# One hybrid decoder layer on eight cores: five edits to the order of small work and loads around TensorE

### What does this kernel compute?

```python
def _layer(x, c, pool_buf, lru_buf, lru_h, ffn_buf, start, ...):
    ada = (jax.nn.silu(c) @ w_ada + b_ada)[:, None, :]              # (B, 1, 6D)
    shift1, scale1, gate1, shift2, scale2, gate2 = jnp.split(ada, N_ADA, axis=-1)
    h = rmsnorm(x, g_pre1) * (1.0 + scale1) + shift1
    z = h @ w_in                                                      # (B, T, IN_WIDTH)
    u_pool, u_lru, g_pool, g_lru = jnp.split(
        z, [POOL_WIDTH, POOL_WIDTH + LRU_WIDTH, POOL_WIDTH + LRU_WIDTH + D_MODEL], axis=-1)
    y_pool, new_pool = pool_mix(pool_buf, u_pool, start, w_pool_grp, pool_scale)
    xc, new_lru_buf = causal_dwconv(lru_buf, u_lru, w_lru_conv, b_lru_conv)
    y_lru, new_h = rglru(lru_h, xc, w_rg, b_rg, w_ig, b_ig, lru_lambda)
    merged = jax.nn.sigmoid(g_pool) * (y_pool @ w_pool_up) + jax.nn.sigmoid(g_lru) * (y_lru @ w_lru_up)
    x = x + gate1 * rmsnorm(merged @ w_out, g_post1)
    h = rmsnorm(x, g_pre2) * (1.0 + scale2) + shift2
    up = h @ w_ffn_up                                                 # (B, T, 2*D_FF)
    upc, new_ffn_buf = causal_dwconv(ffn_buf, up, w_ffn_conv, b_ffn_conv)
    gt, val = jnp.split(upc, 2, axis=-1)
    f = jax.nn.gelu(gt, approximate=True) * val
    x = x + gate2 * rmsnorm(f @ w_ffn_down, g_post2)
    return x, new_pool, new_lru_buf, new_h, new_ffn_buf
```

### What was edited?

Conditioning loads: from unit 2 on, S1A asks for the next conditioning tile ahead of the gate weights, and `ada_step` takes it. Each round of `lru` now has one conditioning item, and the first two rounds of the merge have three. The own tokens' `h` (`h_main`): chunks 1 and 3 are computed a stage earlier in `front`, 4 and 5 after the first S1A, 6 and 7 after the first P1. Pool: the copies of the pool state's rows are emitted later (`E2`), and the evictions of the group 3 wait for the last reader of the rows instead of for the scans. Norm steps: two for each chunk of the output projection's second half up to chunk 8, then three, where there were three and two in turn; the halo of `h2` is masked in one operation and not in 16. A small Ln is issued ahead of the output projection and of the last down projection.

```diff
--- before.py
+++ after.py
@@ -324,6 +324,10 @@
         self.release(b, nb, [t])
         return self.A(r, r, AF.Exp, scale=-0.5, after=[t])
 
+    def table_early(self, after):
+
+        self.A(self.fix[:, 0, 0:1], self.ones[:, 0:1], AF.Ln, after=after)
+
 
     def build(self):
         nc = self.nc
@@ -377,9 +381,9 @@
         return nc
 
 
-    def ada_item(self, m, i, bank):
+    def ada_item(self, m, i, bank, loaded=None):
         cv = self.cvec
-        w, wt, wi = self.wload(self.w_ada, m * 8 + i)
+        w, wt, wi = loaded or self.wload(self.w_ada, m * 8 + i)
         tok = None
         for j in range(2):
             for k in range(DK):
@@ -542,12 +546,13 @@
         z0(4)
         h_prev(5)
         h_main(0)
+        h_main(1)
         normed(range(6, 11), xm, N, tr, t_nm)
         ada_pair(6)
         z0(5)
         h_prev(6)
-        h_main(1)
         h_main(2)
+        h_main(3)
         normed(range(11, DK), xm, N, tr, t_nm)
         ada_pair(7)
         z0(6)
@@ -557,14 +562,17 @@
         self.z0_wi = 3
         self.w_rot = 4
         self.t_front_u = [P.cur("act"), P.cur("dve")]
-        self.h_left = lambda: [h_main(i) for i in range(3, 8)]
+        self.h_main = h_main
         self.ada_queue = [(m, i) for m in (2, 3, 4, 5) for i in range(8)]
 
-    def front_end(self):
+    def front_end(self, part):
+
 
         P = self.P
-        self.h_left()
-        self.t_h15 = self.A(self.h15[:, :, 0:15], self.hp[:, :, NP - 15:NP], AF.Copy, after=self.t_hp[DK - 1])
+        for i in ((4, 5), (6, 7))[part]:
+            self.h_main(i)
+        if part:
+            self.t_h15 = self.A(self.h15[:, :, 0:15], self.hp[:, :, NP - 15:NP], AF.Copy, after=self.t_hp[DK - 1])
         self.t_front = [P.cur("act"), P.cur("dve")]
 
     def ada_step(self, cnt=1):
@@ -572,13 +580,19 @@
             if self.ada_queue:
                 m, i = self.ada_queue.pop(0)
                 self.ada_flip ^= 1
-                self.ada_item(m, i, 6 + self.ada_flip)
+                self.ada_item(m, i, 6 + self.ada_flip, self.ada_loaded.pop(0) if self.ada_loaded else None)
+
+    def ada_ask(self):
+
+        m, i = self.ada_queue[0]
+        self.ada_loaded.append(self.wload(self.w_ada, m * 8 + i))
 
 
     def lru(self):
         P = self.P
         cv = self.cvec
         self.ada_flip = 0
+        self.ada_loaded = []
         U = self.f32v(O_U, 2, SU)
         xc = [self.f32v(O_XC + s * 2 * 4 * SN, 2, SN) for s in range(2)]
         xcb = [self.bfv(O_XCB + s * 2 * 2 * SN, 2, SN) for s in range(2)]
@@ -611,6 +625,8 @@
             d = info[i]
             if i + 1 < 16:
                 w_next.append(self.wload(self.w_in, 4 + units[i + 1][1]))
+            if i > 1:
+                self.ada_ask()
             wg, wgt, wgi = self.wsm_load(blk)
             if i == 0:
                 jobs = self.z0_jobs
@@ -751,10 +767,11 @@
 
         self.t_ylru = []
         S1A(0)
-        self.front_end()
+        self.front_end(0)
         S1B(0)
         S1A(1)
         P1(0)
+        self.front_end(1)
         S1B(1)
         for i in range(16):
             P2(i)
@@ -765,9 +782,9 @@
                 if i + 2 == 7:
                     info[7]["pe_u"] = P.cur("pe")
             if i == 14:
-                self.pool_first(info[14]["fin"] + [info[14]["pe_g"], info[15]["xcb"], u_out[0]])
+                self.pool_first(info[14]["fin"], [info[14]["tuu"], info[14]["pe_g"], info[15]["xcb"], u_out[0]])
             if i + 1 < 16:
-                self.ada_step(2 if i < 2 else 1)
+                self.ada_step()
                 P1(i + 1)
             if i + 2 < 16:
                 S1B(i + 2)
@@ -779,7 +796,7 @@
         self.store(self.o_lh_s, self.sth[:], self.t_lru)
 
 
-    def pool_first(self, half_free):
+    def pool_first(self, half_free, rows_free):
 
 
         P = self.P
@@ -825,16 +842,21 @@
                 b, tok, hb, th = z[g][c]
                 u = U[s][c]
                 us = u[:, PR:PU].rearrange("p (s t) -> p s t", s=SEQS)
-                free = [u_done.get(g), half_free if g == 3 else self.t_lru]
+                free = [u_done.get(g), rows_free if g == 3 else self.t_lru]
                 e0 = self.A(u[:, 0:15], self.ap_ps(hb, 15), AF.Copy, after=[th] + free)
                 self.release(hb, 1, [e0])
                 e1 = self.A(u[:, 15:PR], self.ap_ps(b, NPR), AF.Copy, after=[tok] + free)
                 e2 = self.A(us[:, :, 15:23], self.ap_ps(b, NSAMP, NPR).rearrange("p (s t) -> p s t", s=SEQS), AF.Copy,
                             after=[tok] + free)
                 self.release(b, 3, [e1, e2])
-                e3 = self.A(us[:, :, 0:15], stp[:, ch], AF.Copy, after=free + [t_stp])
-                ev.append([e0, e1, e2, e3])
+                ev.append([e0, e1, e2])
             return ev
+
+        def E2(g, ev):
+            for c in range(2):
+                us = U[(g + 1) % 2][c][:, PR:PU].rearrange("p (s t) -> p s t", s=SEQS)
+                free = [u_done.get(g), rows_free if g == 3 else self.t_lru]
+                ev[c].append(self.A(us[:, :, 0:15], stp[:, 2 * g + c], AF.Copy, after=free + [t_stp]))
 
         def W(g, ev):
             s = (g + 1) % 2
@@ -884,14 +906,18 @@
 
         def rest():
             Z(2)
+            E2(3, ev3)
             dt3 = W(3, ev3)
             ev2 = E(2)
+            E2(2, ev2)
             Z(1)
             ev1 = E(1)
+            E2(1, ev1)
             G(3, dt3)
             dt2 = W(2, ev2)
             Z(0)
             ev0 = E(0)
+            E2(0, ev0)
             G(2, dt2)
             dt1 = W(1, ev1)
             self.merge_first()
@@ -938,7 +964,7 @@
         for q in range(8):
             tg = dict(self.merge_gates) if q == 0 else self.gates(20 + q, 2, prev)
             tg.update(self.gates(12 + q, 0, prev))
-            self.ada_step(2)
+            self.ada_step(3 if q < 2 else 2)
             for (wten, kch, opnd, t_op, bi) in ((self.w_lup, 16, y_lru, self.t_ylru, 2),
                                                 (self.w_pup, 8, y_pool, self.t_ypool, 0)):
                 wsl, wt, wi = self.wload(wten, q, kch)
@@ -1108,10 +1134,12 @@
                     v = samp3(o[:, k, npr:n])
                     t2 = self.Vtt(v, v, modb(4, k), ALU.mult, [t1, self.t_mod[3], self.t_mod[4]])
                     ts.append(self.Vtt(samp3(h2[:, k, npr:n]), v, modb(3, k), ALU.add, [t2]))
-                if H["halo"]:
-                    hh = h2[:, k, 0:HALO]
-                    ts.append(self.Vts(hh, hh, self.sel[:, 0:1], None, ALU.mult, after=ts))
                 h2t[k] = ts
+                if H["halo"] and k == DK - 1:
+                    hh = h2[:, :, 0:HALO]
+                    t = self.Vts(hh, hh, self.sel[:, 0:1], None, ALU.mult, after=ts)
+                    for c in range(DK):
+                        h2t[c].append(t)
 
             for k in range(DK):
                 t1s.append(self.Vtt(o[:, k, 0:n], o[:, k, 0:n], r, ALU.mult, [tr, H["x1_out"][k]]))
@@ -1269,9 +1297,10 @@
             halves["A"]["t_y"] = outs
 
         none = iter(())
+        self.table_early([P.cur("act")])
         outproj("A", Ring([0, 2]), 6, none, lambda ch: 0)
         nA = norm("A", 4)
-        outproj("B", Ring([0, 2]), 6, nA, lambda ch: 3 - ch % 2)
+        outproj("B", Ring([0, 2]), 6, nA, lambda ch: 2 if ch < 9 else 3)
         for _ in nA:
             pass
         nB = norm("B", 6)
```

### What does the profiler show before the change?

The page is one execution under the profiler, slowest core; times in us unless marked ns, Lnnn a source line. Parts: engine busy times, 40 slices in busy tenths (PEclk is TensorE's granted clock), DMA queues, the critical chain, the costliest instruction groups (busy, mean ns, idle before and its releaser), DMA issues.

```text
span 2498.9 us, 42199 instructions; the slowest of 8 cores (2483.8 to 2498.9 us)
## 1 busy us (share of the span) xinstructions
PE 2229.4 (89%) x16896; PEld 1138.0 (46%) x16896; DVE 1070.9 (43%) x2210; ACT 915.5 (37%) x1230; POOL 147.2 (6%) x281
## 2 busy tenths in 40 slices
PE   2456588897899999999899999999999999999995
PEld 0122244443445555555345555555555555555552
DVE  0356497995621111111236666541004765663003
ACT  2446487885310000002354454441114444442101
POOL 0000000000000000000000000000000000000000
PEclk8668799998999999999999999999999999999997
DMA  9994565555355555557878976679767997668972
GB/s 225 248 166 69 97 113 98 94 97 100 60 110 93 100 103 93 101 105 153 184 154 170 188 144 132 133 136 182 133 128 144 194 175 136 136 135 162 199 132 93
DMA packets 61968, 338.43 MB, mean 135 GB/s; under 512 B 7504, under 2 KB 8016, under 8 KB 28240
## 3 DMA queue, kind: packets, MB, share of 16 engines
q0 software_dynamic: 39888, 273.17, 61.8%
q1 hardware_dynamic: 21888, 62.56, 7.6%
HBM read 586.69 MB, written 22.17 MB: 244 GB/s over the span
## 4 chain that ended last, share of the span: by engine, by line
PE 76%; DMA 8%; ACT 7%; DVE 6%; issue 3%; another core or an unknown queue 0%; SPq 0%; DVEq 0%; POOL 0%; ACTq 0%; POOLq 0%
PE ps_all L253 76%; ACT sb_R L230 5%; DMA sb_w<-w_ada 4%; DVE sb_R L233 3%; DVE sb_R L236 2%; DMA sb_R<-xp 2%; DMA sb_R<-x1s 2%; ACT L230 1%; DVE sb_R L256 0%; DMA sb_R<-st_pool 0%; ACT sb_rstd L230 0%; DVE sb_R L247 0%; DVE sb_stl L236 0%; DVEq L145 0%
## 5 line engine op out<-in xcount | busy, mean ns | idle before, releaser
L253 PE MATMUL ps_all<-sb_R,sb_w 128*128 128x512 bf16 (+4 forms) x14592 | 2055.1, 302 | 16.0 <-ACT sb_R L230 15.5
L253 PEld LDWEIGHTS ps_all<-sb_R,sb_w 128*128 128x128 bf16 x14592 | 1039.6, 98 | 1013.5 <-issue 48.1
L230 ACT ACTIVATE sb_R<-ps_all 128x128 f32<-128x128 f32 (+6 forms) x416 | 213.2, 545 | 661.9 <-PE ps_all L253 591.3
L236 DVE SCALAR_TENSOR_TENSOR sb_R<-sb_R,sb_cvec 128x450 f32<-128x450 f32 (+3 forms) x576 | 379.4, 705 | 26.2 <-ACT sb_R L230 14.6
L233 DVE TENSOR_TENSOR sb_R<-sb_R 128x577 bf16<-128x577 f32 (+9 forms) x148 | 166.1, 1122 | 175.6 <-ACT sb_R L230 146.4
L230 ACT ACTIVATE sb_R<-sb_R 128x578 f32<-128x578 f32 (+9 forms) x216 | 207.5, 980 | 86.9 <-DMA sb_R<-xp 44.8
L230 ACT ACTIVATE sb_wsm<-ps_all 128x577 bf16<-128x577 f32 (+1 forms) x64 | 41.9, 655 | 443.7 <-PE ps_all L253 443.5
L230 ACT ACTIVATE sb_R<-ps_all,sb_cvec 128x577 f32<-128x577 f32 (+4 forms) x184 | 170.3, 925 | 22.1 <-DVE sb_R L233 15.6
L243 DVE TENSOR_SCALAR sb_mod<-ps_all,sb_cvec 128x17 f32<-128x17 f32 x96 | 18.2, 231 | 350.5 <-PE ps_all L253 349.8
L233 DVE TENSOR_TENSOR sb_R<-sb_R,sb_mod 128x128 f32<-128x128 f32 x96 | 27.9, 291 | 301.1 <-ACT sb_R L230 297.7
L253 PE MATMUL ps_all<-sb_sl,sb_w 128*128 128x17 bf16 x1536 | 45.8, 172 | 94.2 <-DMA sb_w<-w_ada 58.0
(11 more groups left out here) (56 smaller groups left out, 696.5 us busy)
## 6 DMA issues: line engine op xcount, KB each, us to landing
sb_w<-w_ffn_up POOLq DMA_DIRECT2D x96, 1024.0 KB, 10.0
sb_w<-w_ada POOLq DMA_DIRECT2D x48, 1024.0 KB, 9.9
sb_w<-w_ffn_down POOLq DMA_DIRECT2D x48, 1024.0 KB, 9.8
sb_w<-w_in POOLq DMA_DIRECT2D x36, 1024.0 KB, 11.8
sb_w<-w_out POOLq DMA_DIRECT2D x16, 1024.0 KB, 9.7
sb_R<-xm SPq DMA_DIRECT2D x4, 2312.0 KB, 91.4
sb_R<-xp SPq DMA_DIRECT2D x4, 2048.0 KB, 43.2
sb_w<-w_lru_up POOLq DMA_DIRECT2D x8, 1024.0 KB, 7.7
```

What stands on the lines that cost most here:

```text
L230: return self.P.op("act", lambda e: e.activation(out=out, in_=in_, func=func, **kw), after)
L236: return self.P.op("dve", lambda e: e.scalar_tensor_tensor(out=out, in0=in0, scalar=scalar, in1=in1, op0=op0, op1=op1), after)
L253: return self.P.op("pe", lambda e: e.matmul(out, lhsT=lhsT, rhs=rhs, start=start, stop=stop), after, signal)
```

### How fast was the old version?

| | |
|---|---|
| median of 3 runs | 2496.94 us (2496.76 to 2498.63) |
| profiled execution | 2500.47 us, span 2498.9 us |
| spans of the eight cores | 2483.8 to 2498.9 us |
| TensorE busy | 2229.4 us, 89% of the span |
| VectorE, ScalarE busy | 1070.9 us, 915.5 us |
| the chain that ended last | TensorE 76%, DMA 8%, ScalarE 7%, VectorE 6% |
| TensorE busy, 0 to 125 / 125 to 250 / 250 to 375 us | 42.3 / 75.3 / 88.5 us |
| the same, 500 to 625 / 1125 to 1250 / 1250 to 1375 us | 104.6 / 112.0 / 119.9 us |
| the same, 750 to 1125 us, the merge among it | 375 of 375 us |

### What happened to the run time?

Run time went down by 0.9%.

The changed kernel took 2476.4 us (median of three runs, 2471.48 to 2477.86) against 2497.78 us before, a ratio of 0.991 with a 95% interval of 0.9895 to 0.9925; it is 21 us faster. A fourth run, 2769.4 us with one die at a granted clock near 0.84, is left out, as are such runs of the experiments.

The account below looks back on a forecast made before the run. TensorE, busy 89% of the span, bounds the kernel; only its idle time before the gapless stretch from 750 us and in the norm can be won. 2497 - 32 - 10 - 8 - 2 + 14 = 2459, stated as 2460 us, range 2446 to 2475.

Parts of the forecast that it names:

- the spread of h: Recurrent units: moved h chunks shorten a wait by about 7 us; unit 1's gates start near 233 us instead of 236.6.
- the merge term: First two merge rounds: a third item delays the w_lru_up tile's load, 7 us twice, 14 us lost.
- about 32 us gained: Recurrent units: conditioning waits go, h moves; unit 3's gates start near 275 us instead of 306.7, about 32 us gained.
- the even period that was forecast from the start: Recurrent units: with one conditioning item per round, asked for early, units repeat every 20.66 us from the start.
- 10 forecast: Pool: the conditioning item's 11.08 us bank wait ends as its eviction no longer stands behind the state's load; 10 us gained.
- 8 forecast: Norm: waits like the 1.80 us one and three slow projection chunks; each chunk's first wait stays, about 8 us gained.
- The early Ln: Ln issued ahead of the output and last down projections: the two together give 2 us.
- The path by which the kernel could have become slower: Opening: tile waits become ScalarE, VectorE and transfer waits; chunks cost 5 us, merge 14; about 2506 us, slower 0.03.

### Why was the prediction wrong?

The forecast was 2460 us with a range of 2446 to 2475; the kernel took 2476.4 us. The direction was right, the gain of 37 us was 21.

**Main cause of the measured outcome.** The conditioning change wins 25.6 us in the recurrent units and loses 21.4 us of them in the merge, so it is worth only 1 to 4 us as built: with it undone and the rest kept the kernel took 2477.28 us, against 2476.4 with it. The 21 us that the whole change gains are thus of the size that the pool and norm edits show in the traces, less what the spread of h costs: over the mean of the eight cores the lead on the kernel before grows by 12.9 us in the pool stage (from 23.1, at the first pool tile's halo columns, to 36.0) and by 10.3 us in the norm (from 12.9 to 23.2). That each of these two comes from its own edit is read from the waits that are gone; neither edit was undone alone. With the third conditioning item of the first two merge rounds moved from ahead of the w_lru_up projection to behind it, and nothing else, the kernel took 2451.02 us.

**The first step that failed: the merge term, "7 us twice, 14 us lost".** The mechanism was as forecast, the size was not. Measured 21.4 us over the mean of the cores. On the slowest core the two rounds took 68.77 and 68.12 us from items to items (676.98, 745.75, 813.87), against 56.78 before, 23.3 us more: 17.9 us of waits (9.34 and 8.56), 1.6 us for the two items themselves, and the rest, 3.8 us, in matmuls behind the waits (57.01 and 57.15 us, where the later rounds take 55.11; the granted clock was 0.69 and 0.65 for the first 6 us). The prediction took the tile's landing from the page's median of eight, 7.7 us, which leaves a wait of some 6 us. But that median is of eight loads, six of which are not in this case: here the tile is asked for after a standing queue, three more loads are issued within 2.4 us behind it, and TensorE starts 11.2 us after the issue, 10.4 in the second round. What stretches it stays open. Of the eight cores four, with the same three loads behind, needed only 8.2 to 9.0 us in the first round (7.9 to 10.5 on the eight in the second), and where the tile was issued alone it took some 8.5 us on one core. So the three loads by themselves don't explain the 11.2 us, and the transfers of other cores were not separated from them.

**The second: "about 32 us gained" in the recurrent units.** Measured 28.9 us on the slowest cores' rows and 23.9 us over the mean of the cores (so over the mean this term is off by 8 us, the merge term by 7; on the slowest cores' rows by 3 and 9), with two reasons.

- The forecast counted from one core, the slowest. From the slowest core of the one execution to that of the other, unit 3's gates went from 306.67 to 277.75 us. On the quickest core they had been at 294.55 and came to 276.82. The waits for w_ada were uneven over the cores, and a fix of them pulls the cores together rather than giving each the slowest one's gain: core by core, 25 to 30 us were won on the four that had been latest, 18 to 25 us on the others.
- It counted the spread of h (the chunks of the own tokens' input moved apart) as 3 us gained, from 236.6 us for the old start of unit 1's gates (the slowest core's row has 235.64). It did get their new start right, near 233 us (233.38). But the old start was held by the wait for w_ada; once that is gone, the old placing of h gives 229.11 us. With h placed as before and all else changed, unit 3 starts 7.2 us earlier (269.9 against 277.1, mean of the cores) and the kernel took 2471.08 us. The spread is a loss of 5 to 7 us. It also cost the even period that was forecast from the start: 24.0 us lie between the gates of units 1 and 2, and 20.7 with h placed as before. Chunks 6 and 7 went between unit 0's gates and unit 1's convolution, and held that convolution until 223.78 us, 7 us later than before.

**Right:** The direction was right, and luck had no large part in it, but the pool and the norm came out 5 us better together than forecast and so hid part of the two errors. The pool's wait of 11.08 us is 0.43 us, and the lead grew by 12.9 us (10 forecast; the gate matmuls behind it no longer run slowly, 1.92 us for 11 where 12 took 4.01). The norm gained 10.3 us (8 forecast): the steps still show the 1.67 us wait, once per chunk, the second wait of 1.80 us and the slow chunks are gone. There had been four of these (5.56 to 5.74 us), not three as the forecast counted, which is most of the 2 us between. The early Ln ahead of the last down projection: from the last sum of squares to the end it took 28.5 us and not 30.3, 1.7 us less; the other one's share can't be told apart. That TensorE waits for w_ada because a slot turns too late, and not because the tile is asked for too late, was right as well: without the early ask the kernel took 2472.81 us. The change's early ask is not what brings its gain. The path by which the kernel could have become slower, the tile waits only turning into waits for ScalarE and VectorE, came true for one wait alone: 8.01 us for unit 1's convolution, which was 5.48 us for the conditioning tile before.

**Open.** The profiled execution of the changed kernel (2471.48 us) was the fastest of its three; the two others are 5 to 6 us longer, in one of them by a single core (2476.3 us where the next has 2471.3). So the profiled executions alone, 29 us apart, flatter the change. Other traces show one thing that lengthens single cores by that much: TensorE stands for 5.60, 4.70, 2.53 and 1.67 us, ending between 1999 and 2045 us, in half B of the FFN, behind VectorE steps that wait for the reload of x1s; the changed kernel's profiled execution has no such stand on any core. The longer executions were not traced, so it isn't shown that this was theirs.

### What carries over to other kernels?

Where loads take turns in a fixed number of slots, a load's earliest start is the end of the use that many loads ahead; so before work is moved from one stage to another, count the loads in every stage that takes it, and place the extra one where a long use stands between, since here a third item in each of two rounds cost 21 us together ahead of the long projection and about 1 us each behind it. A start time that is held by one wait is no base for judging another edit: take the wait out of the old schedule first, then compare. And price a wait by a load that is issued in the same situation, not by the tile's median.

### What did the runs show that was not expected?

- The cores of one execution are not alike in a stage full of DMA waits: before, unit 3's gates began between 294.55 and 306.67 us on the eight cores; with one item per round between 275.48 and 278.91 us.
- A stand of TensorE of 8 to 9 us cost about 1.9 us more behind it: 57.01 and 57.15 us for the projections of a round that otherwise take 55.11, with a granted clock of 0.69 and 0.65 in the first 6 us.
- A tile of 1 MB issued together with three more after a standing queue was in use 8.2 to 11.2 us after its issue, depending on the core, against a median of 7.7 us for the same tile on the slowest core.
